# Two chains side by side in the second pass of a gated delta layer: a head's first two steps beside the preceding head's last two, and the block inversions in six sets

## The chip, the cores and the metric

The program runs on one core of a Trainium2 chip, all in float32. The time is microseconds of device time of that core for one execution; lower is better. Engines are PE (TensorE matmuls), PEld (its weight loads), DVE (VectorE), ACT (ScalarE), POOL (GpSimd) and SP (SyncE, which here only issues transfers; its rows are called SPq). Each engine works through its own list in order, and a wait on a semaphore holds back all that stands behind it on that engine.

## The reference, cut to what matters

Four layers run on 512 latent and 256 context tokens. The second is a gated delta layer, and the change is in the part of it that computes this, for both directions:

```python
    lmat = jnp.where(strict, jnp.einsum('bhnid,bhnjd->bhnij', kb, kc) * decay, 0.0)
    a = lmat + jnp.eye(CHUNK, dtype=f32)
    sol = lax.linalg.triangular_solve(a, rhs, left_side=True, lower=True, unit_diagonal=True)
    ...
    def step(S, inp):
        w_i, u_i, qd_i, kd_i, a_i, gl_i = inp
        v_new = u_i - jnp.einsum('bhck,bhkv->bhcv', w_i, S)
        o_i = jnp.einsum('bhck,bhkv->bhcv', qd_i, S) + jnp.einsum('bhij,bhjv->bhiv', a_i, v_new)
        S = S * gl_i[..., None, None] + jnp.einsum('bhck,bhcv->bhkv', kd_i, v_new)
        return S, o_i
```

The kernel takes chunks of 128 tokens: 8 key heads, each with 2 value heads, 2 directions d, and 6 steps s (two over the context, which give no output, then four over the latent tokens).

## The kernel before

**Two passes.** `gdn_heads` first goes over all 48 steps and writes the triangular matrices to memory: `nt` (for each half head, three steps) and its diagonal 32x32 blocks `nb`; it also writes the masked products `at` and the keys `kt`. The second pass runs the recurrence. Between them each 128x128 triangle is inverted in three levels.

**Level 1, POOL.** `load(i)` brings in the 96 diagonal blocks of one head, one to a partition; 60 small instructions on each set (L1940, L1942) invert all of them at once, L1952 turns them, and two transfers (L1954) write them as `xa` and `xb`. There are 8 sets.

**Levels 2 and 3, PE and ACT, by half heads** (hh = 0 to 15, steps 3hh to 3hh+2). PE makes `blocks32(hh)` (L2008), ACT keeps them (`keep32`); PE `blocks64(hh)` (L2020, L2024), ACT `keep64`; PE `cross64(hh)` (L2033), ACT `keep_cross`; PE `whole(hh)` (L2042), ACT `keep_whole`. `blocks32(hh)` needs the 18 transfers of `fin_load(hh)` (L1817 to L1827: off-diagonal parts of `nt` and blocks of `xa`, `xb`, into buffers of hh modulo 2). `blocks64(hh)` needs also the 8 transfers of `diag_load(hh)` (L1839: the diagonal blocks, into `XT[hh % 2]`). SP issues both for all half heads but 0 and 1, whose diagonal blocks POOL loads. `fin_load(hh)` waits until `cross64(hh - 2)` is through (`f6` at hh - 1). `diag_load(hh)` waits until the last `values` of half head hh - 2, which read the same `XT`, is through.

**A step of the recurrence** (i, s), each time for d = 0 and 1: PE multiplies keys by state into `PA` (L2107, from step 1 on); DVE makes the residual R (L2384); PE `values` (L2081) into `PB`; ACT scales it to VW (L2146); PE `grow` (L2099); DVE updates the state S (L2399, or L2397 at step 0). In the four output steps there are also `asked` (L2093), VN (a second copy by ACT of `PB`), the attended product (L2133) and `outputs` on DVE (L2368, L2370, L2376). After a head come the squares (ACT L2242), `means`, `normed` (DVE L2353) and `outward` (eight transposes L2052 on PE and two copies on ACT). There is one S, R, VW and VN, so a head's step 0 stands behind the preceding head's step 5.

The level work is written between the steps by k3 = n modulo 3 of step n: `blocks32(hh+1)` at 0, `blocks64(hh+1)` and `cross64(hh+1)` at 1, `whole(hh+1)` at 2. SP's order there is written out too: at k3 = 0 `diag_load(hh+1)`, at k3 = 1 `fin_load(hh+2)`, and between them one `load_at` for an output step (L1868) and one `load_kt` a head (L1858).

Of the kernel before, what the change touches and what calls it, by code (L numbers as in the profile page):

```python
# [25 lines left out]
HEADS = 8  # L26
# [1688 lines left out]
def gdn_heads(c, qkv, cols, at, gain):  # L1715
# [13 lines left out]
    XT = [half(cut(u, 1536 * n, 1536)) for n in range(2)]  # L1729
    NTA = [cut(u, 3072, 2304), cut(tmp, 0, 2304)]  # L1730
    NT = [half(x[:, 0:1536]) for x in NTA]
    S, R, VW, VN = (cut(u, 3072 + 512 * n, 512).rearrange("p (d v n) -> p d v n", d=2, v=2) for n in range(4))
# [6 lines left out]
    H = flat(c.h[:, :, :])  # L1739
    mats = lambda x, w: x.rearrange("p (u n) -> p u n", n=w)  # L1740
# [5 lines left out]
    NB = [cut(ring, 1024 * n, 1024)[0:96].rearrange("p (r c) -> p r c", r=32) for n in range(2)]  # L1746
    XTR = cut(ring, 2048, 1024)[0:96].rearrange("p (r c) -> p r c", r=32)
    prod = cut(ring, 3072, 256)[0:96]
# [16 lines left out]
    PA, PB = ([bank(2 * k + d) for d in range(2)] for k in range(2))  # L1765
# [12 lines left out]
    kt_out, kt_in, fin_in, xt_in, xt_first = (  # L1778
        [sem(f"{w}{n}") for n in range(2)] for w in ("kt_out", "kt_in", "fin_in", "xt_in", "xt_first"))
    nb_in, xw = ([sem(f"{w}{n}") for n in range(8)] for w in ("nb_in", "x_out"))  # L1780
    chain, turned = sem("solve"), sem("solved")
    zeroed, h_back = sem("zeroed"), sem("h_back")
    f5, f5_k, fx, fx_k, f6, f6_k, fy, fy_k = (sem(n) for n in ("v5", "v5_kept", "x5", "x5_kept", "v6", "v6_kept", "x6", "x6_kept"))
    ks, r, vn, vw, vc, sn, st, qs, oq, av, oav = (
        sem(n) for n in ("ks", "r", "vn", "vw", "vc", "sn", "st", "qs", "oq", "av", "oav"))
# [3 lines left out]
    per6 = lambda i, s, d: 2 * (6 * i + s) + d + 1  # L1789
    per5 = lambda i, s, d: 2 * (5 * i + s) + d + 1  # L1790
# [5 lines left out]
    order = [(i, s) for i in range(HEADS) for s in range(GDN_STEPS)]  # L1796

# [5 lines left out]
    with c.block() as block:  # L1803
        if True:
            def fin_load(sp, hh):

                i, h = hh // 2, hh % 2
                sp.wait_ge(xw[i], 32)
# [20 lines left out]
            def diag_load(sp, hh):  # L1829

                i, h = hh // 2, hh % 2
                sp.wait_ge(xw[i], 32)
                done = (xt_in if hh >= 2 else xt_first)[hh % 2]
                if hh >= 2:
                    sp.wait_ge(vn, per6(*order[3 * (hh - 1) - 1], 1))
                for b in range(4):
                    of = slice(32 * b, 32 * b + 32)
                    for d, k in ((0, "xb"), (1, "xa")):
                        sp.dma_start(six(XT[hh % 2][of, d])[:, :, 32 * b:32 * b + 32],  # L1839
                                     c.gdn[k][i, h, 1 - d, :, b, :].rearrange("u (r n) -> r u n", r=32)).then_inc(done, 16)  # L1840

        @block.sync
        def _(sp):
# [8 lines left out]
            def load_kt(i):  # L1852

                if i >= 2:
                    sp.wait_ge(sn, per5(i - 2, 4, 1))
# [45 lines left out]
            sp.wait_ge(f6, 16)  # L1901
            sp.dma_start(c.h[:, :, 0:LAT], c.spill[:, :, 0:LAT]).then_inc(h_back, 16)
# [5 lines left out]
        def _(pool):  # L1908
# [9 lines left out]
            def load(i):  # L1918

                for h in range(2):  # L1920
                    pool.wait_ge(ntw[2 * i + h], 80)
                if i >= 2:
                    pool.wait_ge(xw[i - 2], 32)
                pool.dma_start(NB[i % 2].rearrange("p r c -> p (r c)"), c.gdn["nb"][i].rearrange("h d u b n -> (h d u b) n")
                               ).then_inc(nb_in[i], 16)
# [8 lines left out]
            for i in range(HEADS):  # L1934
                x = NB[i % 2]
                pool.wait_ge(nb_in[i], 16)
                for j in range(1, 31):
                    n = 31 - j
                    y = prod[:, 0:n * j].rearrange("p (r c) -> p r c", r=n)
                    step(P_.tensor_tensor(y, x[:, j + 1:32, j:j + 1].broadcast_to([96, n, j]),  # L1940
                                          x[:, j:j + 1, 0:j].broadcast_to([96, n, j]), ALU.mult))
                    step(P_.tensor_tensor(x[:, j + 1:32, 0:j], x[:, j + 1:32, 0:j], y, ALU.add))  # L1942
                    if j == 16 and i + 1 < HEADS:
                        load(i + 1)
                    if (i, j) == (1, 14):
                        diag_load(pool, 0)
                    elif (i, j) == (2, 6):
                        diag_load(pool, 1)
                step(P_.memset(x.rearrange("p r c -> p (r c)")[:, 0:1024:33], 1.0))
                if i:  # L1950
                    pool.wait_ge(xw[i - 1], 32)
                step(P_.tensor_copy(XTR, x.rearrange("p r c -> p c r")))  # L1952
                for k, of in (("xa", x), ("xb", XTR)):
                    pool.dma_start(c.gdn[k][i].rearrange("h d u b n -> (h d u b) n"), of.rearrange("p r c -> p (r c)")).then_inc(xw[i], 16)  # L1954
            pool.wait_ge(xw[HEADS - 1], 32)

        @block.tensor
        def _(pe):
# [52 lines left out]
            def blocks64(hh):  # L2011

                n, F = hh % 2, place(hh)
                x = XT[n]
                pe.wait_ge(f5_k, hh + 1)
                pe.wait_ge((xt_in if hh >= 2 else xt_first)[n], 128 * max(1, hh // 2))
# [19 lines left out]
            def whole(hh):  # L2036

                x, F = XT[hh % 2], place(hh)
# [6 lines left out]
            def outward(i, v):  # L2045

                pe.wait_ge(unit, i + 1)
                pe.wait_ge(oq, 8 * min(i + 2, HEADS))
                if i == HEADS - 1:
                    pe.wait_ge(kept_o, 2 * i - 1 + v)  # L2050
                for t in range(4):
                    last = nc.tensor.transpose(bank(4 + v, 128, 128 * t), o_sum[i % 2][:, t, v, :], c.ident[:, :])  # L2052
# [22 lines left out]
            def values(n, d):  # L2075

                i, s = order[n]
                if s:
                    pe.wait_ge(r, per5(i, s - 1, d))
                for v in range(2):  # L2080
                    last = mm(PB[d][:, 128 * v:128 * v + 128], XT[n // 3 % 2][:, d, n % 3, v, :],  # L2081
                              R[:, d, v, :] if s else value(i, v, chunk[d][s]), start=True, stop=True)
                last.then_inc(vn, 1)

            def asked(n, d):

                i, s = order[n]
                m, t = 4 * i + s - 2, chunk[d][s]
                if m >= 2:
                    pe.wait_ge(oq, 2 * (m - 1))  # L2090
                if i >= 2 and d == 0 and s < 4:
                    pe.wait_ge(kept_o, 2 * (i - 2) + s - 1)
                mm(PQ(m, d), qkv[:, i, 128 * t:128 * t + 128], S[:, d].rearrange("p v n -> p (v n)"), start=True, stop=True).then_inc(qs, 1)  # L2093

            def grow(n, d):

                i, s = order[n]
                pe.wait_ge(vw, per5(i, s, d))
                mm(PA[d][:, 256:512], KT[i % 2][:, chunk[d][s], :], VW[:, d].rearrange("p v n -> p (v n)"), start=True, stop=True  # L2099
                   ).then_inc(sn, 1)  # L2100
            for n, (i, s) in enumerate(order):
                hh, k3 = n // 3, n % 3
                if s:
                    for d in range(2):
                        pe.wait_ge(st, per5(i, s - 1, d))
                        t = chunk[d][s]
                        mm(PA[d][:, 0:256], qkv[:, 8 + i, 128 * t:128 * t + 128], S[:, d].rearrange("p v n -> p (v n)"),  # L2107
                           start=True, stop=True).then_inc(ks, 1)
                if hh + 1 < 16:
                    (blocks32, blocks64, whole)[k3](hh + 1)  # L2110
                if k3 == 0:
                    pe.wait_ge(fy_k, hh + 1)
                if s == 0:
                    pe.wait_ge(kt_in[i % 2], 16 * (i // 2 + 1))
                values(n, 0)
                if s >= 2:
                    asked(n, 0)
                values(n, 1)
                if s < 5:
                    grow(n, 0)  # L2120
                if s >= 2:
                    asked(n, 1)
                if s < 5:
                    grow(n, 1)
                if s >= 2:
                    m = 4 * i + s - 2
                    pe.wait_ge(at_in[m % 4], 16 * (m // 4 + 1))
                    if m:
                        pe.wait_ge(oav, 2 * m)
                    for d in range(2):  # L2130
                        pe.wait_ge(vc, per4(i, s - 2, d))
                        for v in range(2):
                            last = mm(PO(d)[:, 128 * v:128 * v + 128], AT_in[m % 4][:, d, v, :], VN[:, d, v, :], start=True, stop=True)  # L2133
                        last.then_inc(av, 1)
                if s == 1 and i >= 2:
                    outward(i - 2, 0)
                    outward(i - 2, 1)
                if k3 == 1 and hh + 1 < 16:
                    cross64(hh + 1)
# [1721 lines left out]
```

## Time and profile before

| | us |
|---|---|
| median of 3 runs (4189.4 to 4211.54) | 4194.78 |
| the profiled execution | 4194.11 |
| its span, first to last instruction | 4192.3 |
| second pass, first `values` to the end of the last attended product (from the span's start) | 1601.7 to 1893.3 |
| mean granted TensorE clock, as a share of 2.4 GHz | 0.967 |

Rows of the timeline give start and duration in us, engine, line, operation, output<-input, shape and how many were merged; a bracket gives the idle time of the engine before it and what ended it. PE shows two rows for each float32 matmul, so 24 matmuls stand as x48. The duration of a merged row runs to the end of its last instruction; since instructions are pipelined, the distance from one row's start to the next one's is what the work takes of the engine.

### The profile page before, as it was taken

How to read it: one execution, taken by the hardware profiler on the slowest of the kernel's cores; microseconds unless marked ns; L12 is line 12 of the kernel's file. 1: busy time of each engine (PE TensorE's matmuls, PEld its weight loads, DVE VectorE, ACT ScalarE, POOL GpSimd, SP SyncE). 2: the span in 40 equal slices, each digit the busy share in tenths (PEclk: the TensorE clock that was granted, in tenths of full speed). 3: DMA queues.
4: the chain of work that ended last, by engine and by line, in shares of the span. 5: the costliest groups of instructions: out<-in, count | busy, mean ns of one | idle time of the engine just before them, and what ended most of it. 6: DMA issues, size and time to landing. Idle time of an engine off the chain costs nothing. (4 is left out here: it accounts for less than half of the span.)

```text
span 4192.3 us, 53471 instructions
## 1 busy us (share of the span) xinstructions
PE 3870.7 (92%) x19878; PEld 2820.9 (67%) x19878; DVE 2551.6 (61%) x4594; ACT 1205.3 (29%) x2519; POOL 1304.3 (31%) x1515
## 2 busy tenths in 40 slices
PE   8899999999999797888999999989999989669998
PEld 4577555555555586777888886568755566668887
DVE  7634899652488884557688876645534428923354
ACT  3155310101222484652121112128611221341112
POOL 1175399200000068820000094849000111530001
PEclk9999999999999899999999999999999999879999
DMA  4542366331111076544345554523011375882222
GB/s 171 196 112 90 122 179 186 116 112 62 58 70 50 21 226 164 118 98 163 129 154 177 173 165 127 154 61 114 19 53 63 124 257 191 246 237 93 76 86 76
DMA packets 287968, 533.16 MB, mean 127 GB/s; under 512 B 177024, under 2 KB 184064, under 8 KB 263424
## 3 DMA queue, kind: packets, MB, share of 16 engines
q1 hardware_dynamic: 216736, 344.70, 25.5%
q0 software_dynamic: 53312, 180.00, 14.3%
q10 hardware_dynamic: 17696, 5.56, 0.6%
q8 instruction: 131, 2.15, 0.2%
q14 instruction: 93, 0.76, 0.1%
HBM read 430.01 MB, written 100.01 MB: 126 GB/s over the span
## 5 line engine op out<-in xcount | busy, mean ns | idle before, releaser
L570 PE MATMUL P<-hu,ring 128*128 128x384 f32 (+1 forms) x2448 | 743.0, 457 | 6.0 <-PEq L849 3.6
L570 PEld LDWEIGHTS P<-hu,ring 128*128 128x128 f32 x2448 | 465.5, 190 | 258.7 <-issue 5.8
L887 PE MATMUL P<-area,ring 128*128 128x256 f32 (+1 forms) x1880 | 484.4, 413 | 29.5 <-PEq L2605 16.0
L887 PEld LDWEIGHTS P<-area,ring 128*128 128x128 f32 x1880 | 356.1, 191 | 147.8 <-issue 38.4
L570 PE MATMUL P<-area,ring 128*128 128x256 f32 (+1 forms) x1584 | 443.2, 432 | 3.7 <-DVE area L733 3.0
L570 PEld LDWEIGHTS P<-area,ring 128*128 128x128 f32 x1584 | 301.7, 191 | 127.9 <-issue 5.4
L887 PE MATMUL P<-area,hu 128*128 128x256 f32 (+1 forms) x1104 | 297.2, 424 | 5.5 <-DVE hu L1010 5.5
L1147 POOL TENSOR_TENSOR fold<-mod,vec 128x16 f32<-128x16 f32 (+1 forms) x5 | 10.1, 2018 | 862.6 <-DMA s_fb<-area 365.0
L887 PEld LDWEIGHTS P<-area,hu 128*128 128x128 f32 x1104 | 209.3, 190 | 84.2 <-DVE hu L1010 7.7
L3010 DVE SCALAR_TENSOR_TENSOR area<-area 128x1024 f32<-128x1024 f32 x124 | 189.6, 1529 | 17.4 <-ACT area L3086 15.3
L2478 POOL TENSOR_TENSOR area<-area 128x512 f32<-128x512 f32 (+2 forms) x98 | 177.1, 1807 | 7.7
L570 PE MATMUL P<-hu 128*128 128x384 f32 x504 | 172.0, 491 | 7.9 <-DVE hu L723 5.8
L2476 POOL TENSOR_TENSOR area<-area 128x512 f32<-128x512 f32 (+2 forms) x104 | 165.8, 1595 | 33.9 <-DMA area<-in_s_bn 30.5
L1133 POOL TENSOR_TENSOR hu<-tmp 128x768 f32<-128x768 f32 (+1 forms) x4 | 6.3, 1564 | 504.3 <-ACT tmp L1125 504.3
L1407 PE MATMUL P<-area 128*128 128x256 f32 (+2 forms) x480 | 155.4, 428 | 7.6 <-PEq L373 5.3
L2477 POOL TENSOR_TENSOR area<-area 128x512 f32<-128x512 f32 (+2 forms) x104 | 162.2, 1559 | 0.0
L1429 PE MATMUL P<-tmp,area 128*128 128x128 f32 x1152 | 152.4, 275 | 0.0
L2747 PE MATMUL P<-hu,ring 128*128 128x512 f32 (+1 forms) x448 | 147.8, 491 | 1.9 <-ACT area L2834 1.9
L570 PEld LDWEIGHTS P<-hu 128*128 128x128 f32 x504 | 96.3, 192 | 77.4 <-DVE hu L723 6.6
L626 ACT ACTIVATE tmp<-P 128x384 f32<-128x384 f32 (+1 forms) x153 | 66.8, 448 | 256.9 <-PE P L570 256.9
L1429 PEld LDWEIGHTS P<-tmp,area 128*128 128x128 f32 x1152 | 140.0, 192 | 0.4 <-ACT tmp L1455 0.2
L3648 DVE SCALAR_TENSOR_TENSOR stat<-tmp,area,stat 128x510 f32<-128x510 f32 (+1 forms) x224 | 133.9, 634 | 4.5
(495 smaller groups left out, 7193.4 us busy)
## 6 DMA issues: line engine op xcount, KB each, us to landing
ring<-in_w_ffn_in SPq DMA_DIRECT2D x44, 1024.0 KB, 4.8
area<-in_w_mod SPq DMA_DIRECT2D x70, 512.0 KB, 3.5
ring<-s_c POOLq DMA_DIRECT2D x18, 1152.0 KB, 9.4
stat<-in_w_mod SPq DMA_DIRECT2D x40, 512.0 KB, 3.4
s_c<-area POOLq DMA_DIRECT2D x32, 576.0 KB, 3.2
ring<-in_w_ffn_out SPq DMA_DIRECT2D x24, 704.0 KB, 4.1
area<-s_b POOLq DMA_DIRECT2D x16, 1024.0 KB, 6.0
hu<-s_c POOLq DMA_DIRECT2D x14, 1152.0 KB, 9.7
```

What stands on the lines that cost most here:

```text
L570: last = mm(to, col(a, k), b[:, k, :], start=fresh and k == 0, stop=k == q - 1, skip_group_check=True)
L626: copy = lambda o, i: nc.scalar.activation(o, i, ACT.Copy)
L887: last = mm(to, a[:, 128 * k:128 * k + 128], b[k], start=fresh and k == 0, stop=k == q - 1, skip_group_check=True)
L1147: gp.tensor_tensor(c.fold[:, 0, :, 0:e], mods(self.base + 8), col(gain), ALU.mult)
L1407: last = nc.tensor.matmul(S[n % 2][:, a:b], q(i, j, t), k(i, j, key, key + b - a), start=True, stop=rope is None, skip_group_check=window)
L1429: last = nc.tensor.matmul(O[n % 2], v(i, j, key), probT[:, n % 2, b * 128:b * 128 + 128], start=b == 0, stop=b == len(tiles) - 1)
L2476: tt(out, re_, a, ALU.mult)
L2477: step(tt(tmp, im_, b, ALU.mult))
L2478: step(tt(out, out, tmp, ALU.add if sign > 0 else ALU.subtract))
L2747: last = nc.tensor.matmul(pair_of(g, j)[:, a:b], w(j, k), c.u[:, k, a:b], start=k == 0, stop=k == KD - 1)
L3010: return c.nc.vector.scalar_tensor_tensor(out=junk, in0=weights, scalar=1.0, in1=c.view(CONDS, 2, D)[:, cc % 2, :], op0=ALU.mult, op1=ALU. ...
L3648: ins = vec_fn.scalar_tensor_tensor(out=acc[:, lo:hi], in0=tmp[:, lo + sh:hi + sh], scalar=taps[:, j, sh + 2:sh + 3], in1=acc[:, lo:hi], o ...
```

## The change

**Stages.** The second pass runs over stages k = -2 to 31. `main(k)` is output step (k // 4, k % 4 + 2). `ahead(k)` is step 0 or 1 of the next head, present when k % 4 is 2 or 3. So stages with k % 4 of 0 and 1 hold one step (s = 2, 3), and those with 2 and 3 hold two (s = 4 beside the next head's 0, s = 5 beside its 1). S, R, VW and VN exist twice, by the head's parity, and so do the semaphores of their chain. `PA` and `PB` of one head parity and direction share one bank, and `grow` therefore also waits for VN (`vc`).

**Level work.** With q = k // 2, even stages hold `whole(q+1)` ahead of the main step's `values`, and `blocks32(q+2)` behind all values. Odd stages hold `blocks64(q+2)` and `cross64(q+2)` in these places. `XT` has a third buffer (zeroed by DVE after the first pass, semaphore `third`).

**SP.** Before the stages it issues `fin_load(2)` and `diag_load(2)`. In even stages it issues `diag_load(q+2)` for half heads 3 to 10, in odd ones `fin_load(q+4)`. POOL issues `diag_load` for half heads 11 to 15 once its sets are done. The wait of `fin_load(hh)` on `f6` is as it was.

**POOL.** The same 768 blocks are taken in 6 sets of 128, with the same instructions on 128 partitions in place of 96. A set crosses head boundaries: set 0 needs half heads 0 to 2.

**Other places.** `outward` goes through the banks of its head's parity, and step 0 of a head waits for the copies of the outward before it there (`kept_o`). All eight squares of a head stand in one piece on ACT at the end of stage k % 4 = 0.

```diff
-            for n, (i, s) in enumerate(order):
-                hh = n // 3
-                if s % 3 == 0 and 1 <= hh < 15:
-                    diag_load(sp, hh + 1)
-                if s >= 2 and 4 * i + s + 1 < 32:
-                    load_at(4 * i + s + 1)
-                if s % 3 == 1 and hh + 2 < 16:
-                    fin_load(sp, hh + 2)
-                if s == 5 and i + 2 < HEADS:
-                    load_kt(i + 2)
+            fin_load(sp, 2)
+            diag_load(sp, 2)
+            for k in STAGES:
+                q = k // 2
+                if 3 <= k + 3 < 4 * HEADS:
+                    load_at(k + 3)
+                if k % 2 == 0 and 3 <= q + 2 < BY_POOL:
+                    diag_load(sp, q + 2)
+                if k % 2 and 3 <= q + 4 < 16:
+                    fin_load(sp, q + 4)
+                if k % 4 == 3 and k // 4 + 2 < HEADS and k >= 0:
+                    load_kt(k // 4 + 2)
...
-            pool.wait_ge(xw[HEADS - 1], 32)
+            pool.wait_ge(xw[SETS - 1], 32)
+            for hh in range(BY_POOL, 16):
+                diag_load(pool, hh)
...
+            for k in STAGES:
+                q, now, soon = k // 2, main(k), ahead(k)
+                if now:
+                    asks(*now)
+                if soon and soon[1]:
+                    asks(*soon)
+                if k % 2 == 0 and 1 <= q + 1 < 16:
+                    whole(q + 1)
+                elif k % 2 and 1 <= q + 2 < 16:
+                    blocks64(q + 2)
+                if now:
+                    i, s = now
+                    values(i, s, 0)
+                    asked(k, i, s, 0)
+                    values(i, s, 1)
+                    if s < 5:
+                        grow(i, s, 0)
+                    asked(k, i, s, 1)
+                    if s < 5:
+                        grow(i, s, 1)
+                    if s == 4 and i:
+                        outward(i - 1, 0)
+                        outward(i - 1, 1)
+                if soon:
+                    values(*soon, 0)
+                    values(*soon, 1)
+                if k % 2 == 0 and 1 <= q + 2 < 16:
+                    blocks32(q + 2)
+                elif k % 2 and 1 <= q + 2 < 16:
+                    cross64(q + 2)
+                if now:
+                    attended(k, *now)
+                if soon:
+                    grow(*soon, 0)
+                    grow(*soon, 1)
```

Two places show what moved. The first is SP's list, near the start of the second pass. In the kernel before, the last two of `fin_load(3)`'s 18 transfers are followed by one `load_at` (L1868), one `load_kt` (L1858) and the first of `diag_load(3)` (L1839). Names in brackets are semaphores under the names of their first use; the first on L1839 stands for `vn` here.

```order
L1826 DMA hu<-gdn_nt 64x6x64
L1827 DMA hu<-gdn_nt 64x6x64
L1868 DMA ring<-gdn_at 128x512 [waits open_mod_in7_18]
L1858 DMA area<-gdn_kt 128x768 [waits open_mod_in1_12]
L1839 DMA hu<-gdn_xb 32x6x32 [waits open_weights_9,ln1_0_rooted_116]
L1839 DMA hu<-gdn_xa 32x6x32
```

In the changed kernel the last two of `fin_load(3)` (L1834, L1835) are followed by two `load_at` (L1881) and then by `fin_load(4)` (from L1825 on); the first name on its first row stands for `f6`.

```order
L1834 DMA hu<-gdn_nt 64x6x64
L1835 DMA hu<-gdn_nt 64x6x64
L1881 DMA ring<-gdn_at 128x512 [waits open_ctx_in4_39,open_s5_act_61]
L1881 DMA area<-gdn_at 128x512 [waits open_mod_in15_26]
L1825 DMA hu<-gdn_nt 32x6x32 [waits open_conds_in_5,open_w_in3_46,ln1_0_centred_119]
L1826 DMA hu<-gdn_nt 32x6x32
L1827 DMA hu<-gdn_xa 32x6x32
L1828 DMA hu<-gdn_xb 32x6x32
```

And `diag_load(3)` (L1852) comes behind the 18 transfers of `fin_load(4)`:

```order
L1834 DMA hu<-gdn_nt 64x6x64
L1835 DMA hu<-gdn_nt 64x6x64
L1881 DMA area<-gdn_at 128x512 [waits open_mod_in15_26]
L1852 DMA hu<-gdn_xb 32x6x32 [waits open_mod_in4_15,ln1_0_centred_119]
L1852 DMA hu<-gdn_xa 32x6x32
L1852 DMA hu<-gdn_xb 32x6x32
```

So a half head's diagonal blocks stood ahead of the next half head's `fin_load` and now stand behind it; this order holds for half heads 3 to 10.

The second place is PE, stage 3 of the changed kernel: step 5 of head 0 beside step 1 of head 1. `hu` and `tmp` in the rows are the two chains. L2104 multiplies keys by state, L2046 and L2050 are `blocks64(3)`, L2119 is `values`, L2128 `asked`.

```order
L2104 MATMUL P<-hu,area 128x256 [waits open_mod_in10_21] x2
L2104 MATMUL P<-tmp,area 128x256 [waits open_mod_in11_22] x2
L2046 MATMUL P<-hu,ring 32x32 [waits k_up_mod_landed0_72,mla_out_whole_142]
L2046 MATMUL P<-hu,ring 32x32 x23
L2050 MATMUL P<-ring,hu 32x32 x12
L2119 MATMUL P<-hu 128x128 [waits open_mod_in0_11]
L2119 MATMUL P<-hu 128x128
L2128 MATMUL P<-hu,area 128x256 [waits open_mod_in14_25]
```

And the same in the kernel before, step 1 of head 1, where the level work of the same half head stands: L2020 and L2024 are `blocks64(3)`, L2081 `values`, L2099 `grow`, L2033 `cross64(3)`.

```order
L2020 MATMUL P<-hu,ring 32x32 x23
L2024 MATMUL P<-ring,hu 32x32 x12
L2081 MATMUL P<-hu 128x128 [waits open_lam_in_8]
L2081 MATMUL P<-hu 128x128
L2081 MATMUL P<-hu 128x128 [waits open_lam_in_8]
L2081 MATMUL P<-hu 128x128
L2099 MATMUL P<-hu,area 128x256 [waits open_vecs_in_10] x2
L2033 MATMUL P<-hu 64x64 [waits mla_out_whole_142]
```

The two steps that stood behind one another are one stage now, and `blocks64`, with its wait for the transfers, stands ahead of the values of both heads.

## Rows read from the trace of the kernel before

**Rows 1.** Busy time by stretch (columns: window, length, PE, PEld, DVE, ACT, POOL, PEclk, DMA).
```profile
1602.00:1893.00 291.00, 255.03 (x3608) 206.25 (x3607) 153.95 (x529) 170.83 (x566) 186.46 (x355) 0.97 0.48 113
1790.00:1795.00 5.00, 5.00 (x62) 3.81 (x53) 0.85 (x4) 2.41 (x8) 4.45 (x8) 0.50 0.49 96
```

**Rows 2.** Waits of the stretch 1602 to 1905: total us, times, longest.
```profile
PEld P L2008 <- issue: 14.1, 11, 3.8
PE P L2008 <- DMA hu<-gdn_nt: 11.6, 6, 3.6
PEld P L2020 <- issue: 9.3, 15, 2.0
```

**Rows 3.** Timeline of PE, steps 3 to 5 of head 4.
```profile
1768.15 1.03 PE L2107 MATMUL P<-hu,area 128*128 128x256 f32 x4
...
1770.22 0.60 PE L2093 MATMUL P<-hu,area 128*128 128x256 f32 x2
1770.65 0.61 PE L2081 MATMUL P<-hu 128*128 128x128 f32 x4
...
1773.40 1.03 PE L2107 MATMUL P<-hu,area 128*128 128x256 f32 x4
1774.36 0.61 PE L2020 MATMUL P<-hu,ring 128*32 128x32 f32 x47
...
1779.99 0.92 PE L2033 MATMUL P<-hu 128*64 128x64 f32 x24 [0.80 <-ACT hu L2146]
1780.83 1.13 PE L2107 MATMUL P<-hu,area 128*128 128x256 f32 x4
...
1789.79 0.87 PE L2008 MATMUL P<-hu 128*32 128x32 f32 x48 [3.61 <-DMA hu<-gdn_nt]
1790.59 2.08 PE L2081 MATMUL P<-area,hu 128*128 128x128 f32 x8
```

**Rows 4.** Timeline of ACT, the same stretch: squares, then copies for step 4.
```profile
1773.67 0.31 ACT L2242 ACTIVATE area<-stat 128x128 f32<-128x128 f32 x1
...
1774.11 0.31 ACT L2242 ACTIVATE area<-stat 128x128 f32<-128x128 f32 x1
...
1777.43 2.50 ACT L2146 ACTIVATE hu<-P 128x256 f32<-128x256 f32 x8
```

**Rows 5.** Timeline of SP's queue: one fin_load, its load_at, one diag_load.
```profile
1753.73 0.38 SPq L1817 DMA_DIRECT2D hu<-gdn_nt  x1
...
1763.12 0.63 SPq L1827 DMA_DIRECT2D hu<-gdn_nt  x1
1763.79 0.61 SPq L1868 DMA_DIRECT2D ring<-gdn_at  x1
1766.09 0.31 SPq L1839 DMA_DIRECT2D hu<-gdn_xb  x1
...
1769.34 0.44 SPq L1839 DMA_DIRECT2D hu<-gdn_xa  x1
```

**Rows 6.** SP's last diag_load issue for half head 5, and PE's blocks64(5) behind it.
```profile
1680.72 0.74 SPq L1839 DMA_DIRECT2D hu<-gdn_xa  x1
1683.54 0.60 PE L2020 MATMUL P<-hu,ring 128*32 128x32 f32 x47 [1.61 <-DMA hu<-gdn_xa]
```

**Rows 7.** Start of the pass: SP's last transfer of fin_load(2) and PE's blocks32(2).
```profile
1618.22 0.63 SPq L1827 DMA_DIRECT2D hu<-gdn_nt  x1
1621.92 0.87 PE L2008 MATMUL P<-hu 128*32 128x32 f32 x48 [3.18 <-DMA hu<-gdn_nt]
```

**Rows 8.** POOL's turning copy of the 8 sets (first and last start at the end).
```profile
L1952 POOL COPY ring<-ring x8: 1975/1991/2030, 1529.5 to 1813.9; 96x1024 f32<-96x1024 f32 x8
```

**Rows 9.** PE: the last cross64, and the last attended product of the pass.
```profile
1871.58 0.92 PE L2033 MATMUL P<-hu 128*64 128x64 f32 x24 [0.29 <-ACT hu L2146]
...
1892.14 1.13 PE L2133 MATMUL P<-hu,ring 128*128 128x128 f32 x8 [0.23 <-DVE stat L2376]
```

**Rows 10.** SP's first row behind that cross64 (L1902, which waits for it).
```profile
1872.54 0.55 SPq L1902 DMA_DIRECT2D hu<-spill  x1
```

More of the change, by code:

```diff
@@ L1831, in diag_load @@
                 i, h = hh // 2, hh % 2
[L1832 to L1835, printed above, removed]
+                for g in sets_of(hh):
+                    sp.wait_ge(xw[g], 32)
+                done = (xt_first if hh < 3 else xt_in if hh < BY_POOL else xt_last)[hh % 3]
+                if hh == 2:
+                    sp.wait_ge(third, 1)
+                elif hh > 2:
+                    i, s = order[3 * (hh - 2) - 1]
+                    sp.wait_ge(vn[i % 2], per6(i, s, 1))
+                    i = hh // 2
                 for b in range(4):
@@ L2073, in _ @@
             pe.wait_ge(made, 48)
[L2075 to L2111, printed above, removed]
+            def asks(i, s):
+                p = i % 2
+                for d in range(2):
+                    pe.wait_ge(st[p], per5(i, s - 1, d))
+                    t = chunk[d][s]
+                    mm(PA[p][d], qkv[:, 8 + i, 128 * t:128 * t + 128], S[p][:, d].rearrange("p v n -> p (v n)"),
+                       start=True, stop=True).then_inc(ks[p], 1)
@@ L2135, in _ @@
[L2135 to L2139, printed above, removed]
-            for i in range(HEADS - 2, HEADS):
-                for v in range(2):
-                    outward(i, v)
+                    pe.wait_ge(kt_in[p], 16 * (i // 2 + 1))
+                    if i >= 2:
+                        pe.wait_ge(kept_o, 2 * (i - 2) + 2)
+                else:
+                    pe.wait_ge(r[p], per5(i, s - 1, d))
@@ L2144, in _ @@
+            for v in range(2):
+                outward(HEADS - 1, v)
         @block.scalar
@@ L2280, in _ @@
-            i = HEADS
-            squares(i - 1, range(4))
-            for v in range(2):
-                outward(i - 2, v)
-            act.wait_ge(mean, i)
+                            last = copy(VW[p][:, d, v, :], PB[p][d][:, 128 * v:128 * v + 128], scale=col(i, 3, s, d, v))
+                        last.then_inc(vw[p], 1)
+                    if s >= 2:
+                        copy(VN[p][:, d], pair(PB[p][d])).then_inc(vc, 1)
+            for k in STAGES:
+                q, now, soon = k // 2, main(k), ahead(k)
+                if k == 1:
+                    act.wait_ge(ntw[15], 80)
+                if now:
+                    weighted(*now)
+                if k % 2 == 0 and 1 <= q + 1 < 16:
+                    keep_whole(q + 1)
+                elif k % 2 and 1 <= q + 2 < 16:
+                    if q + 2 == 2:
+                        act.wait_ge(third, 1)
+                    keep64(q + 2)
+                i = k // 4
+                if k % 4 == 2 and i >= 1:
+                    outward(i - 1, 0)
+                    outward(i - 1, 1)
+                if soon:
+                    weighted(*soon)
+                if k % 2 == 0 and 1 <= q + 2 < 16:
+                    keep32(q + 2)
+                elif k % 2 and 1 <= q + 2 < 16:
+                    keep_cross(q + 2)
+                if k % 4 == 0 and i >= 1:
+                    squares(i - 1, range(4))
+                elif k % 4 == 1 and i >= 1:
+                    act.wait_ge(mean, i)
+                    nc.scalar.activation(rs, rs, ACT.Sqrt).then_inc(root, 1)
@@ L2337, in _ @@
                     masked(i + 1)
+            for m in (2, 3):
+                dve.wait_ge(at_out[m], 16 * 8)
+            V.memset(XT[2].rearrange("p d s v n -> p (d s v n)"), 0.0).then_inc(third, 1)
             dve.wait_ge(ntw[14], 80)
@@ L2405, in _, with residuals @@
-            outputs(47)
-            normed(HEADS - 2)
+            def residuals(i, s):
+                p = i % 2
+                for d in range(2):
+                    dve.wait_ge(ks[p], per5(i, s - 1, d))
+                    for v in range(2):
+                        last = stt(out=R[p][:, d, v, :], in0=PA[p][d][:, 128 * v:128 * v + 128], scalar=col(i, 1, s, d, v),
+                                   in1=value(i, v, chunk[d][s]), op0=ALU.mult, op1=ALU.add)
+                    last.then_inc(r[p], 1)
@@ new lines, in _ @@
+            for k in STAGES:
+                now, soon, i = main(k), ahead(k), k // 4
+                if k == 1:
+                    dve.wait_ge(ntw[15], 80)
+                if now:
+                    residuals(*now)
+                if soon and soon[1]:
+                    residuals(*soon)
+                if k >= 1:
+                    outputs(k - 1)
+                if k % 4 == 1 and i >= 1:
+                    means(i - 1)
+                elif k % 4 == 2 and i >= 1:
+                    normed(i - 1)
+                if now and now[1] < 5:
+                    grown_states(*now)
+                if soon:
+                    grown_states(*soon)
```

230 lines of the change are left out of this document (107 added, 123 removed).

## The prediction

> **What bounds the kernel now.** The time per stretch comes first, for the second pass alone: of 291 us PE is busy 255, ACT 171, DVE 154 [rows 1]. So PE carries the pass, but 36 us of it are idle. The waits say where: in the view of its weight loads they add up to 14.1 us at `blocks32` and 9.3 at `blocks64`, 23.4 together, and where the matmul's view names what ended them, it is a transfer into `hu` [rows 2]. PE's timeline shows the rest: a step in which no transfer is late takes 1773.40 - 1768.15 = 5.25 us and has no gap, one with `blocks64` and `cross64` 1780.83 - 1773.40 = 7.43 us with a gap of 0.80 for ACT, and behind the 3.61 us gap at `blocks32(10)` eight rows of `values` take 2.08 us where four take 0.61 [rows 3], at a granted clock of 0.50, the 1.2 GHz level [rows 1]. The transfers are late because SP is slow to issue, not because they are large: 18 issues take 1763.75 - 1753.73 = 10.0 us, one `load_at` 0.61, 8 issues 1769.78 - 1766.09 = 3.7 [rows 5]. That is 15 us with the second `load_at`, of the 18.2 us that a half head has (291.6 / 16). SP is nearly full, and the change to its order decides this case.
>
> **What the stages give by themselves.** I lay PE's work by the starts in the timeline: 1770.65 - 1770.22 = 0.43 us for each 256-column product [rows 3] (two 128-column ones the same), so 0.86 for each of keys, values, asked, grow and attended over both directions; `blocks32` 0.56, `blocks64` 0.92, `cross64` and `whole` 0.85 each, `outward` 1.04. The head has 5 + 6 + 4 + 5 + 4 = 24 of the first kind, 20.6 us, 6.4 of level work and 1.04: 28 us of the 36.4 it now takes. The stages can't reach 28, since ACT answers about 0.7 us after `values`, VN now stands between VW and `grow` (0.26 a direction), and more waits lie in PE's list:
> - k % 4 = 0: PE's work 5.7, the VN wait 0.4: 6.2 us.
> - k % 4 = 1: eight squares in one piece on ACT (0.44 each [rows 4], 3.5 us) delay VW by about 1 us, then `cross64` stands in front of the attended product and waits for ACT's copies and the six of `keep64` (2.50 us for the eight copies [rows 4]): 9.6 us.
> - k % 4 = 2: work 8.7, of which step 0 of the next head waits 1 us for the two `outward` copies, and 0.6 more: 10.3 us.
> - k % 4 = 3: work 8.2, `cross64` again waits 1.4 and the state of the next head 0.4: 10.0 us.
>
> The sum is 36.1 a head. Six serial steps with their late transfers cost 36.4, so the overlap alone would give 8 x 0.3 = 2 us; the two stages at the front cost what steps 0 and 1 of head 0 cost now. If ACT never kept PE waiting it would be 28 a head, 67 us less.
>
> **POOL.** A set is the same 60 instructions whether 96 or 128 partitions are used, so I take its duration as it is: (1813.9 - 1529.5) / 7 = 40.6 us [rows 8]. Set 0 starts half a head, 7.3 us, later (it needs half head 2) and is written near 1544, just ahead of SP's first use at 1546. The last is ready near 1745 in place of 1817. POOL is not waited for in either kernel. If 128 partitions took a third longer, 54 us a set, sets 1 to 4 would still be ahead of the slowed pass. Nothing is gained by it directly.
>
> **The loop that the new order closes.** SP's list is now fin(q+4), diag(q+3), fin(q+5) and so on. `fin_load(q+4)` waits for `f6`, that is `cross64(q+2)`, which PE does in stage 2q+1. Behind it in the same queue stands `diag_load(q+3)`, without which `blocks64(q+3)` in stage 2q+3 can't start; and `cross64(q+3)`, six us behind, releases the next round. Before, `fin_load` found its wait long fulfilled, since the same `cross64` was three steps older. One round now is:
> - start of `cross64` to SP's next issue: 1872.54 - 1871.58 = 0.96 [rows 9, 10];
> - 18 issues: 10.0 here; the 14 in the stretch run from 9.7 to 12.7, and I take 10.4;
> - one `load_at` 0.7, and every second round a `load_kt` of 0.45, 0.25 on average;
> - 8 issues: 3.7 here; the others run to 5.1 (the first, 6.7), middle 4.6, which I take;
> - landing: 1683.54 - 1681.46 = 2.1 from the end of the last issue to `blocks64` [rows 6] (others 1.5 to 3.2);
> - `blocks64` to `cross64`: 1779.99 - 1774.36 = 5.63 [rows 3]; at the half clock about 7.0, and 6.5 in the stage where VW falls away: 6.5.
>
> Sum 25.5 us a half head. Without the loop PE would be at `blocks64` 14 us after `cross64` by way of stage k % 4 = 2 and 10.3 by way of stage 0, where the loop needs 19.0: so it binds every time, with 5 and 8.7 us idle. Gaps of 3.6 and 3.2 us were each followed by the half clock [rows 3, 7], which is why I take the slow values for the last term. Even all low ends (9.7, 3.7, 1.5, full clock 5.2) give 22 us, above the 18.0 of the laid stages. The high ends give 29.
>
> **The sum.** `fin_load(2)` ends as before, 1618.85 [rows 7], so stage 0 waits for it as step 3 did, to 1621.9. Then SP: `diag_load(2)` 6.7, `fin_load(3)` 9.9, two `load_at` 1.3: `fin_load(4)` starts at 1636.9. With 10.4 + 0.7 + 4.6 + 2.1, `blocks64(3)` starts at 1654.7 and `cross64(3)` at 1661.2. Seven more rounds bring `diag_load(10)`, the last that SP issues: 1661.2 + 7 x 25.5 = 1839.7 for `cross64(10)`. It stands at 1779.99 now [rows 3]: **+59.7 us**. From there POOL, long free, loads half heads 11 to 15 and waits only for `values` two stages older (8 issues of 0.57 us, 4.6), so the loop is open: 1.8 us for the end of stage 17, 10.3 + 10.0 for 18 and 19, 2 x 36.1 for heads 5 and 6, 21.8 for head 7, which has no next: 116.1. Before, 1893.3 - 1780.0 = 113.3 [rows 3, 9]. **+2.8 us**. The tail behind the last product (squares, norm, `outward`) stays. DVE's zeroing of the third buffer delays the first state by some 1.7 us, hidden in the wait for `fin_load(2)`. Together +62.5 us on the profiled execution's 4194.1, which is as good as the median 4194.8: **4257 us**, 1.5% slower.
>
> The Trainium skill's page "DMA: Bandwidth & Descriptors" (Anatomy of one DMA) says that a DMA's semaphore wait is done by the issuing sequencer before dispatch, so that a queue behind it is held; SP's rows agree as far as they go, for the row behind `cross64` starts 0.96 us after it [rows 9, 10]. The same page's rules for kernel authors advise to issue a DMA early and wait late, so that its fixed cost is hidden. By that rule the third `XT` and the two stages of lead would remove the waits of rows 2, 23 us and the half clock behind them: near 4163 us. That result is rival 1.
>
> **Rivals.**
> 1. The overlap works and the loop is not closed, because transfers are issued early enough (SP reaches each `fin_load` late, or the issue cost falls when the queue isn't full). Then 23 us of waits [rows 2] and some 8 us of half clock (three stretches like that of [rows 1]) go, if the new waits on ACT are hidden by the second chain: 4163. It would need 18 + 8 issues in under 9 us, against 13.7 to 17 measured. 4%. By the stages as laid, without late transfers, 4192, no change: 3%.
> 2. The loop binds but cheaply: low ends, 22 to 23 us a round, and the clock recovers. `cross64(10)` at 1658 + 7 x 22.5 = 1815, and stages of 34 us a head later: +29, 4223. For it: `fin_load` took 9.7 to 10 where POOL was silent. 12%.
> 3. The loop and more: stages 18 to 31 also run slow, since ACT's long pieces and `cross64` in front of the attended product give PE gaps of over 2 us, which [rows 3] shows may halve the clock; 40 us a head there and 27 a round: 1663 + 189 = 1852, then 126: +85, 4279. 15%.
> 4. POOL takes a third longer on 128 partitions and its set 0 delays the first pass by up to 11 us; on top of the loop 4268. 3%.
>
> My forecast has 63%. **Range** 4222 to 4286: it takes in rivals 2 to 4 and leaves out rival 1. **Chances:** a measurement of this kernel can tell about 0.5%, 21 us, from no change. Faster by more 0.04, within 0.05, slower by more 0.91.
>
> **What would show it.** The SP timeline: first issue of each `fin_load` 1 us behind the start of a `cross64`, with SP idle before it, from half head 5 to 12; `blocks64` (L2046) idle for a transfer 5 to 9 us in stages 3 to 17 and not from stage 19 on; L2046 starts 24 to 27 us apart; granted clock near 0.8 in that stretch; `cross64(10)` near 1840 and the last attended product near 1956. If `blocks64` doesn't wait for a transfer, or the period is under 20 us, the central step is wrong. If the last heads take under 34 us each, my reading of ACT's waits is too dark; over 39, too bright.

## The result and the profile after

The changed kernel takes 4263.06 us (median of 4, 4261.99 to 4268.37) against 4196.7 for the kernel before, measured beside it: a ratio of 1.0162 with a 95% interval of 1.0149 to 1.0175, so 66 us slower. The profiled execution has a span of 4260.2 us against 4192.3, +67.9, and a mean granted clock of 0.961 against 0.967.

Busy time by stretch of the changed kernel, as [rows 1]: the same window of 291 us, then the stretch in which SP loads XT, then the one in which POOL does (columns: window, length, PE, PEld, DVE, ACT, POOL, PEclk, DMA share, GB/s).
```profile
1602.00:1893.00 291.00, 216.16 (x3015) 177.81 (x3014) 118.74 (x411) 137.65 (x448) 143.68 (x268) 0.89 0.39 92
...
1640.00:1840.00 200.00, 141.06 (x1920) 116.84 (x1918) 77.79 (x269) 90.92 (x300) 97.42 (x181) 0.87 0.36 84
...
1840.00:1960.00 120.00, 97.96 (x1314) 80.51 (x1312) 64.03 (x221) 68.98 (x234) 17.85 (x32) 0.98 0.29 74
```
PE was idle 36 us of the first window before and is idle 75 us of it now. No engine has taken over: all are less busy than in [rows 1], and the DMA share has fallen from 0.48 to 0.39. That is the picture of a chain of waits. The waits from 1600 to 1975 name it (as [rows 2]: us in total, times, longest), PEld's first, then PE's:
```profile
PEld P L2046 <- issue: 54.9, 15, 9.2
PEld P L2059 <- ACT hu L2188: 16.8, 15, 1.5
PEld P L2119 <- issue: 8.0, 7, 1.2
...
PE P L2046 <- DMA hu<-gdn_xa: 49.3, 9, 8.8
PE P L2059 <- ACT hu L2188: 12.3, 14, 1.1
```
Of the waits at `blocks32`, 14.1 us in [rows 2], 1.9 are left, one wait at the start of the pass (its transfers end at 1617.4 there): this is what the change promises. Those at `blocks64` (L2020 there, L2046 here), 9.3 us before, are 54.9. One round of the loop, first on PE, with the granted clock of the stretch behind the wait:
```profile
1683.73 0.92 PE L2059 MATMUL P<-hu 128*64 128x64 f32 x24 [0.76 <-ACT hu L2188]
...
1703.87 0.87 PE L2046 MATMUL P<-hu,ring 128*32 128x32 f32 x48 [5.88 <-DMA hu<-gdn_xa]
...
1704.00:1710.00 6.00, 6.00 (x91) 5.58 (x91) 0.00 (x0) 2.06 (x7) 5.10 (x12) 0.53 0.37 147
...
1710.58 0.63 PE L2059 MATMUL P<-hu 128*64 128x64 f32 x14 [0.27 <-ACT hu L2188]
```
and on SP's queue (the answer to [rows 5]):
```profile
1684.74 0.30 SPq L1825 DMA_DIRECT2D hu<-gdn_nt  x1
...
1694.37 0.63 SPq L1835 DMA_DIRECT2D hu<-gdn_nt  x1
1695.04 1.35 SPq L1881 DMA_DIRECT2D area<-gdn_at  x1
1696.50 0.37 SPq L1852 DMA_DIRECT2D hu<-gdn_xb  x1
...
1699.90 0.44 SPq L1852 DMA_DIRECT2D hu<-gdn_xa  x1
1700.38 0.44 SPq L1881 DMA_DIRECT2D ring<-gdn_at  x1
1711.59 0.30 SPq L1825 DMA_DIRECT2D hu<-gdn_nt  x1
```
`cross64` starts at 1683.73 and `fin_load` 1.01 us behind it. Its 18 issues take 10.3 us, `load_at` follows, the eight issues for XT (L1852) end at 1700.34, and `blocks64` starts 3.5 us later with 5.88 us of idle PE ahead of it. The 6 us from there run at 0.53 of full clock, nearly all at the 1.2 GHz level, and 6.7 us on stands the next `cross64`, 1.01 us behind which SP issues again. Between 1700.8 and 1711.6 SP has nothing to do: it waits for PE, and then PE waits for it.

### The profile page after: what moved, and what is told of

Read it like the earlier page. It is cut to its first block and busy times, and to the rows that moved or that the text cites. A ratio compares the mean times of both kernels' runs of the same rounds, so it can differ in the third digit from the quotient of the medians.

```text
span 4260.2 us, 53361 instructions
## 1 busy us (share of the span) xinstructions
PE 3882.6 (91%) x19878; PEld 2834.3 (67%) x19878; DVE 2555.0 (60%) x4595; ACT 1205.6 (28%) x2519; POOL 1260.1 (30%) x1425
## 3 DMA queue, kind: packets, MB, share of 16 engines
q0 software_dynamic: 54496, 180.98, 14.1%
## 5 line engine op out<-in xcount | busy, mean ns | idle before, releaser
L3073 DVE SCALAR_TENSOR_TENSOR area<-area 128x1024 f32<-128x1024 f32 x124 | 189.5, 1529 | 17.6 <-ACT area L3149 15.4
```

Of the source, the lines that this page charges most:

```text
L3073: return c.nc.vector.scalar_tensor_tensor(out=junk, in0=weights, scalar=1.0, in1=c.view(CONDS, 2, D)[:, cc % 2, :], op0=ALU.mult, op1=ALU. ...
```

## Experiments

All runs below, except where their edit says otherwise, start from the changed kernel. The kernel before took 4194.9 to 4197.5 us beside them.

### 1. XT's transfers one stage earlier

```diff
-                if k % 2 == 0 and 3 <= q + 2 < BY_POOL:
-                    diag_load(sp, q + 2)
+                if k % 2 and 3 <= q + 3 < BY_POOL:
+                    diag_load(sp, q + 3)
                 if k % 2 and 3 <= q + 4 < 16:
                     fin_load(sp, q + 4)
```


> The changed kernel with one edit in SP's list: in an odd stage, diag_load(q+3) is issued ahead of fin_load(q+4), in place of one stage later and behind it. Theory A (the loop cross64, fin_load, diag_load, blocks64, cross64 costs the time): seven rounds from cross64(3) to cross64(10) took 176 us in the changed kernel, 25.1 each; from stage 19 on, where the loop is open, a half head takes 18.3. So 7 x 6.8 = 48 us go: about 4215 us, no wait of blocks64 on a transfer over 1 us after stage 3, clock near full in the pass. Theory B (the stages themselves cost it: cross64 ahead of the attended product, ACT's long pieces, the shared banks): the wait only moves to another place and the time stays near 4260.

Measured: 4204.97 us (4196.91 to 4215.41), ratio 1.0018 (1.0005 to 1.0032). Waits and busy time of this kernel, views as above:
```profile
PEld P L2059 <- ACT hu L2188: 18.9, 15, 1.4
PEld P L2046 <- issue: 9.6, 15, 4.6
...
1640.00:1840.00 200.00, 172.27 (x2640) 142.01 (x2638) 105.74 (x368) 121.67 (x401) 111.90 (x206) 1.00 0.45 106
```
Two lines of order, with the same issues, transfers and engines, take away 58 of the 66 us. That is more than the 48 that I expected: in the profiled execution the seven rounds give 47.8 of it, `cross64(3)` starts another 6.9 sooner (1649.66), and what is behind `cross64(10)` takes 119.0 us as before; the last 3 us arise behind the pass. The wait at `blocks64` falls from 54.9 to 9.6 us, with no wait for XT behind stage 1, a round from 25.1 to 18.3 us (`cross64(3)` to `cross64(10)`: 128.0 / 7), and the granted clock of the stretch rises from 0.87 to 1.00. The loop is shown as the cause. What is left is not faster than the kernel before: a head takes 36.6 us against 36.4, and the largest wait is now `cross64` for ACT's copies, twice a head.

### 2. A third of fin_load behind XT's transfers

```diff
                 if k % 2 and 3 <= q + 4 < 16:
-                    fin_load(sp, q + 4)
+                    fin_load(sp, q + 4, (0,))      # the first 12 issues
+                if k % 2 == 0 and 3 <= q + 3 < 16:
+                    fin_load(sp, q + 3, (1,))      # X5 and far, 6 issues
```
(Part 0 is the `near`, `x_lead` and `x_tail` loop; part 1 what follows it.)

> The changed kernel with one edit: of fin_load's 18 issues the last 6 (X5 and far) stand behind XT's 8 instead of ahead of them. Theory A (the loop of the closed stretch is the sum of the issues between a cross64 and the next blocks64 on SP's queue): fin_load takes 8.9 to 10.3 us for 18, so 6 of them are 3.0 to 3.4 us; each of the 7 rounds from cross64(3) to cross64(10) falls from 25.1 to about 21.9 us, and the time by 21 to 24 us, to 4239 to 4242 us. The wait of blocks64 for XT shrinks by as much but does not go. Theory B (what the first experiment took away was the traffic of fin_load in front of XT's transfers, or the landing, which 12 issues cause nearly as well as 18): rounds of 24 to 25 us, 4255 to 4263 us.

Measured: 4228.59 us (4220.14 to 4235.3), ratio 1.0081 (1.0064 to 1.0097). Rounds of 24 to 25 us, as by theory B, are ruled out; theory A holds in its direction, but 34 us were gained where 21 to 24 were expected. Rounds are 20.7 us on average. Their parts, as means over the seven rounds from `cross64(3)` to `cross64(10)`, worked out from the timelines of PE and SP:

| part of a round, us | predicted | changed kernel | this one |
|---|---|---|---|
| `cross64` to SP's first issue | 0.96 | 1.02 | 1.02 |
| `fin_load`, 18 issues (12 here) | 10.4 | 9.67 | 6.44 |
| `load_at`, `load_kt`, gaps | 0.95 | 1.26 | 0.86 |
| XT's 8 issues | 4.6 | 4.32 | 4.19 |
| to `blocks64` | 2.1 | 2.12 | 2.24 |
| `blocks64` to next `cross64` | 6.5 | 6.73 | 5.93 |
| sum | 25.5 | 25.1 | 20.7 |

The six issues are worth 3.23 us a round, as priced. The rest comes mostly from the last line: PE idles less ahead of `blocks64`, and in every second round it runs on at full clock. In this kernel, a gap of 0.41 us and the stretch behind it read
```profile
1726.86 0.60 PE L2050 MATMUL P<-hu,ring 128*32 128x32 f32 x47 [0.41 <-DMA hu<-gdn_xa]
...
1727.00:1731.50 4.50, 3.69 (x92) 3.35 (x87) 2.05 (x8) 2.42 (x8) 3.95 (x8) 1.00 0.48 116
```
and `cross64` comes 4.84 us behind `blocks64` there, where the changed kernel takes 6.15 to 6.71 us in the same stage of a head. (`blocks64` is L2050 in this kernel. In the other odd stage, where ACT has the squares ahead of its copies, the distance is 6.5 us at full clock too, in experiment 1, against 6.5 to 7.2 in the changed kernel.) So a shorter wait pays twice. The expectation left out two things: the clock, which gives some 0.8 us a round or 6 in all, and the rounds on the way to `cross64(3)`, which starts at 1649.4 in place of 1656.5, another 7. The profiled execution was the fastest of the four (4220.14 us), so these parts add up to 38 us, more than the 34 by which the median fell. In every second round the wait is down to 0.4 us or nothing, where I had expected it to stay: there the loop and the stages' own length are about even.

### 3 and 4. Where POOL takes over

```diff
-    BY_POOL = 11
+    BY_POOL = 8          # in the other kernel: 16, never
```


> The changed kernel with BY_POOL = 8: POOL issues the diagonal blocks of half heads 8 to 15, SP only those of 3 to 7. Theory A: three rounds of the loop fewer, 3 x 6.8 = 20 us less: about 4243. Theory B: no difference, 4263.

> The changed kernel with BY_POOL = 16: SP issues the diagonal blocks of all half heads from 2 on, so that the loop is closed to the end. Theory A: five rounds more at 25.1 in place of 18.3, 34 us more: about 4297, and blocks64 waits 3 to 9 us in every odd stage. Theory B: no difference, 4263.

Measured: 4239.19 us (4237.65 to 4243.19), ratio 1.0105 (1.0089 to 1.0122), for POOL from half head 8, and 4283.1 us (4280.32 to 4284.54), ratio 1.0207 (1.0189 to 1.0224), for never. In the medians that is -24 and +20 us. In the first, rounds are 25.7 us up to `cross64(7)` at 1761.04 and then 17.6, 19.0 and 17.6. In the second, `cross64(10)` and `cross64(14)` start at
```profile
1834.89 0.92 PE L2059 MATMUL P<-hu 128*64 128x64 f32 x24 [1.09 <-ACT hu L2188]
...
1928.70 0.92 PE L2059 MATMUL P<-hu 128*64 128x64 f32 x24 [0.88 <-ACT hu L2188]
```
That is 23.5 us a round with POOL silent, so the loop runs on as long as SP feeds it. By the distances between these products, three rounds moved to POOL take 54.2 us in place of 72.2, and four moved to SP 93.8 in place of 73.3: 6.0 and 5.1 us for each. The rest of the 24 us of the first median does not lie in the pass, which ends 17.1 us sooner. The 4297 that I expected counted five rounds and the 25.1 of the busy stretch; there are four, since `diag_load(15)` has no `fin_load` ahead of it, and they are shorter. With this the switch at half head 11 in the changed kernel is seen for what it is: the place where the loop opens.

### 5. The six sets alone, in the kernel before

```diff
-            for i in range(HEADS):
-                x = NB[i % 2]
-                pool.wait_ge(nb_in[i], 16)
+            for g in range(SETS):
+                x = NB[g % 2]
+                pool.wait_ge(nb_in[g], 16)
...
```
(with the buffers, loads and stores on 128 partitions as in the change)

> The kernel before with one part of the change alone: the block inversions in six sets of 128, the second pass as it was. Theory A: POOL is not waited for, a set takes the same 40.6 us, so the time is that of the kernel before within 5 us (4192 to 4202); the last turning copy stands near 1740 in place of 1814. Rival: a set of 128 takes a third longer, 54 us, set 0 comes late for SP's first fin_load and the first pass grows by up to 11 us: 4205 to 4208.

Measured: 4190.32 us (4186.93 to 4196.73), ratio 0.9989 (0.9979 to 0.9998). The turning copy of the sets in the changed kernel, the row that answers to [rows 8]:
```profile
L1971 POOL COPY ring<-ring x6: 1940/1986/2010, 1537.2 to 1743.5; 128x1024 f32<-128x1024 f32 x6
```
(1743.5 - 1537.2) / 5 = 41.3 us a set, against 40.6 on 96 partitions: a third more blocks for 2% more time. POOL's last set is done 69 us sooner (its copy starts at 1744.7 in this run, at 1813.9 in the kernel before), and the time shows that nobody had waited for it; a gain of 0.1%, if any.

### 6. cross64 behind the attended product

On top of experiment 1, in PE's program:
```diff
-                elif k % 2 and 1 <= q + 2 < 16:
-                    cross64(q + 2)
                 if now:
                     attended(k, *now)
+                if k % 2 and 1 <= q + 2 < 16:
+                    cross64(q + 2)
```


> The queue's order of the first experiment (XT's transfers issued one stage earlier, ahead of fin_load's) and, beside it, in PE's program cross64 behind attended in the odd stages instead of ahead of it. In the profile of the first experiment cross64 has an idle of 1.01 and 0.99 us ahead of it in each head, each time for the copies that close the chain before it; attended depends on nothing as fresh. Theory A (the gap is a place where PE has no other ready work): with attended between them the two gaps go, 2.0 us a head, over 7 to 8 heads 14 to 16 us: 4189 to 4191 us, just under the kernel before (4194.9). Theory B (the copies on ACT, not PE's order, set the pace of a stage, so the gap only moves to the next product that needs a copy): 4203 to 4207 us, as the first experiment, with 1 us gaps ahead of grow or attended instead.

Measured: 4192.13 us (4185.73 to 4194.77), ratio 0.9988 (0.9978 to 0.9997). Theory A: `cross64` stands without a gap from half head 3 on, and two rounds take 34.9 us in place of 36.6. By the ratios it is 13 us faster than experiment 1, a little under the 14 to 16 expected.

### 7 and 8. The squares split, and that once more

On top of experiment 6, ACT takes the squares of steps 1 and 2 of the output in stage k % 4 = 3, of 0 and 3 in stage k % 4 = 0:
```diff
+                if k % 4 == 3 and k > 0:
+                    squares(i, (1, 2))
                 if k % 4 == 0 and i >= 1:
-                    squares(i - 1, range(4))
+                    squares(i - 1, (0, 3))
```


> As the kernel with cross64 behind attended, and the eight squares of a head on ACT in two groups of four: those of the outputs that are complete early in the stage before, the other four where all eight stood. In the profiles so far grow waits 1.34 to 1.49 us for ACT in the one stage of a head in which ACT has the eight squares ahead of its copies. Theory A (ACT's order makes that gap): it shrinks to under 0.5 us and a head is 1.0 to 1.4 us shorter, 7 to 11 us in all under the kernel with cross64 behind attended: 4179 to 4184 us if that one is at 4190. Theory B (four squares are as bad in the earlier stage as eight in the later one, since that stage's own copies wait behind them): the same time as the kernel with cross64 behind attended, within 3 us, with a new gap ahead of a product of the earlier stage.

> The kernel with the split squares once more, unchanged, in five rounds, to narrow its interval against the kernel before (ratio so far 0.9967, interval 0.9953 to 0.9981). Expected if the first measurement holds: 4180 to 4184 us, ratio 0.996 to 0.997 with an upper end under 0.999. If it was a lucky set of executions: 4185 to 4192 us and an interval that reaches 1.

Measured: 4181.82 us (4178.24 to 4191.16), ratio 0.9967 (0.9953 to 0.9981), and again 4184.47 us (4177.19 to 4192.78), ratio 0.9968 (0.9956 to 0.9979). It beats both kernels, by 0.3% and 1.9%. Busy time, and PE around `outward`, in the first of the two:
```profile
1640.00:1840.00 200.00, 186.94 (x2868) 154.04 (x2867) 113.22 (x398) 134.77 (x448) 120.69 (x221) 1.00 0.49 116
...
1740.02 0.67 PE L2136 MATMUL P<-tmp,area 128*128 128x256 f32 x2 [0.20 <-ACT tmp L2188]
...
1741.41 1.04 PE L2075 MATMUL P<-ident,tmp 128*128 128x128 f32 x8
1743.46 1.13 PE L2119 MATMUL P<-area,hu 128*128 128x128 f32 x8 [1.01 <-ACT area L2188]
```
Two rounds take 33.8 us ((1855.00 - 1652.29) / 6). PE is busy 187 of 200 us at full clock, so little of the pass is left to gain by removing waits in this order. The largest gap left is 1.01 us a head: `outward`'s transposes use a bank of the chain whose step 0 comes next, and `values` waits until ACT has copied them out. I left it, since DVE writes what they transpose (1.22 us from 1739.93) just before they start.

### 9. All of XT by SP, with the order mended

Experiment 7's kernel with
```diff
-    BY_POOL = 11
+    BY_POOL = 16
```


> The kernel with the split squares, with XT of the last five half heads loaded by SP too instead of by POOL. In the changed kernel the same step made the time 20 us longer, since each further round waited for SP's list of issues. Theory A (with XT ahead of fin_load the list is issued in some 14 us, inside the 16.9 us that PE takes for a round, so it no longer matters who issues): 4180 to 4184 us, no wait ahead of blocks64 in the last five rounds. Theory B (SP's total of issues is what costs, in whatever order): the last five rounds grow from 16.9 to over 20 us, 4195 to 4200 us.

Measured: 4182.05 us (4175.4 to 4191.57), ratio 0.9967 (0.9956 to 0.9977): no difference from experiment 7, with no wait ahead of `blocks64` in the last five rounds; the one of half head 12 reads
```profile
1793.31 0.61 PE L2046 MATMUL P<-hu,ring 128*32 128x32 f32 x47
```
The edit that cost 20 us in experiment 4 costs nothing here. SP's total of issues is the same in both; only what stands behind what differs. Theory A holds.

## Why the prediction was right

Forecast 4257, measured 4263. The mechanism, its place and its end were as told. The signs named for it came, two of them at the edge: the starts of `blocks64` are 23.3 to 27.3 us apart (24 to 27 named), its waits in stages 3 to 17 are 2.9 to 8.8 us (5 to 9), and the granted clock of the stretch is 0.87 (near 0.8). The terms compare as follows.

- **POOL and the lead.** A set takes 41.3 us, predicted 40.6; the last is written near 1746, predicted 1745; not waited for (experiment 5).
- **The start of the loop.** `cross64(3)` at 1656.54, predicted 1661.2, so 4.7 us early; `blocks64(3)` at 1649.85 (row below) where I had 1654.7, of which 3 us had arisen by the start of `fin_load(4)` (1633.90, predicted 1636.9): `diag_load(2)` took 3.9 us, and I had taken the 6.7 of the slow row.
- **The round.** 25.1 us, predicted 25.5. By parts the table above: `fin_load` was priced 0.7 too high (I leaned to the 12.7 of a single row), `load_at` and its gaps 0.3 and the last part 0.2 too low. Seven rounds: 2.8 us.
- **Behind the loop.** From `cross64(10)` to the end of the last attended product 1951.33 - 1832.34 = 119.0 us, predicted 116.1. The stages from 18 on take 10.5, 9.8 and 36.6 a head where I laid 10.3, 10.0 and 36.1; head 7's end takes the other 1.7. That the sum of a head came within 0.5 us is partly luck, since two errors in it cancel. I had laid 28.0 us of work and 8.1 of waits; in the head from 1854.51 to 1891.14, at full clock, the trace has PE busy 31.5 of 36.6 us and so idle 5.1. The work was laid too low: [rows 3] themselves give 5.25 us for a step without a gap, which less 0.56 for `blocks32` is 4.7 for the five products that I laid at 4.3. (By their parts the works of stages 2 and 3 add up to 8.5 and 7.8, where I wrote 8.7 and 8.2.) The gaps stand where I had put them, 1 us ahead of `cross64`, 1.3 ahead of `grow` for the squares, 1 ahead of step 0 for `outward`:
```profile
1649.85 0.87 PE L2046 MATMUL P<-hu,ring 128*32 128x32 f32 x48 [4.77 <-DMA hu<-gdn_xa]
...
1832.34 0.92 PE L2059 MATMUL P<-hu 128*64 128x64 f32 x24 [1.09 <-ACT hu L2188]
...
1841.21 1.13 PE L2119 MATMUL P<-area,hu 128*128 128x128 f32 x8 [1.01 <-ACT area L2188]
...
1851.37 0.92 PE L2059 MATMUL P<-hu 128*64 128x64 f32 x24 [1.01 <-ACT hu L2188]
...
1866.45 0.67 PE L2136 MATMUL P<-tmp,area 128*128 128x256 f32 x2 [1.34 <-ACT tmp L2188]
...
1950.20 1.13 PE L2146 MATMUL P<-tmp,ring 128*128 128x128 f32 x8 [0.23 <-issue]
```
- **The pass in all.** Its last attended product ends 58.1 us later than in [rows 9] (1951.33 against 1893.27), predicted 62.5: -4.7 for the start, -2.8 for the rounds, +2.9 behind them.
- **What the sum left out.** The span grew by 67.9, so 10 us arise behind the pass, in stages that the change does not touch. The pass alone would have given 4252, and 4263 came out: that the whole came within 6 us of the forecast is in part luck, since two misses of opposite sign cancel. Most of the 10 us, 7, stands in a late layer (before at L2803, after at L2866), whose products from the first to the last take 152.2 us before and 159.0 after. One of its waits for ACT alone is 9.0 us longer:
```profile
PE P L2803 <- ACT tmp L2834: 8.8, 1, 8.8
```
in the kernel before, against, in the changed one,
```profile
PE P L2866 <- ACT tmp L2897: 17.8, 1, 17.8
```
The two runs of one and the same kernel (experiments 7 and 8) agree to 0.4 us at the end of the pass (1880.1 and 1879.8), are 3.4 us apart at the first product of this line and 6.2 at its last (3736.9 against 3743.1). So a difference of that size appears behind the pass without a change; over the profiled executions of all the kernels here the products of this line take 151.6 to 160.7 us. Whether the changed order has a share in the rest stays open: in the medians, too, the changed kernel and seven of the nine runs of the experiments lie 1.8 to 11.4 us above what the shift of their pass gives, experiments 7 and 8 at -2.5 and 1.0.
- **Rival 1** (the loop is not closed because issues come early enough) asked for 18 + 8 issues in under 9 us; they took 14.0. The Trainium skill's page "DMA: Bandwidth & Descriptors", in its rules for kernel authors, advises to issue early and wait late. Experiment 1 bears this out and shows its limit: a transfer counts as issued early only if nothing that waits late stands ahead of it in its queue. The Trainium skill's page "Trainium Kernel Development and Optimization" (Key Constraints) adds that issuing from several engines only saves the sequencer's issue time. Here that time was what mattered while the loop was closed (experiments 3 and 4: 5 to 6 us a round), and nothing once it was open (experiment 9).
- **Rivals 2 to 4.** Rival 2 (a cheap loop, the clock recovers) had rounds of 22.5 us; they took 25.1, at a lowered clock behind the gaps. Rival 3 (the last stages slow too) had 40 us a head there; they take 36.6 at full clock, with no gap over 1.5 us. It leaned on [rows 3] for gaps of over 2 us, but the gap in those rows is 3.61 us, ahead of `blocks32(11)`, not (10) as I wrote. Rival 4 (POOL a third slower) falls with the 41.3 us a set. The passage on what bounds the kernel sets eight rows of `values` at the half clock (2.08 us) beside four at the full one (0.61); the fair comparison is with eight, which take 1.16 us (at 1642.79 in the kernel before).

The overlap itself, with the queue mended, brought no gain (experiment 1), as the 36.1 us for the laid stages against 36.4 had said. It became one only when PE's order put ready work in front of `cross64`, which waits for ACT (experiment 6), and ACT's squares were spread (experiment 7).

## What to carry to other kernels

When work moves to an earlier stage, write out each issuing queue as a list of waits and issues, and look for a wait on a product that needs, a round later, a transfer standing behind that wait: the loop's length is the issues between them and PE's work that closes it. Fewer issues shortened it here (experiment 2), a second issuing engine opened it from the half head on that it took over (experiment 3), and their order alone opened it throughout (experiment 1); once it was open, their engine made no difference (experiment 9). A shorter idle time of TensorE may pay twice, since behind gaps of some microseconds the rows show the lower clock. And here interleaving two chains paid only once products that were ready stood directly in front of the one that waits for a copy.

## What the runs showed of the hardware

- An issue on SP's queue comes every 0.48 us in undisturbed stretches (eight in 3.76 us), for XT's as for most of `fin_load`'s transfers; the slowest `fin_load` of the loop averages 0.57 (18 in 10.3), the slowest `diag_load` 0.73 (8 in 5.8); POOL's own issue of the same transfers takes 0.57.
- The second issue behind SP's wait for `cross64` (L1826) took 0.44, 1.59, 0.84, 1.35, 1.35, 0.44 and 0.44 us in the seven rounds, where the third took 0.44. I have no cause for it.
- GpSimd does the same instructions on 128 partitions in 41.3 us a set as on 96 in 40.6.
- Behind TensorE's gaps of 2.9 to 8.8 us in the loop the granted clock of the next 5 to 6 us averages 0.51 to 0.74, so at least part of them runs at the 1.2 GHz level; behind gaps of 0.4 us (experiment 2) and with gaps of 1.0 us (experiment 1) it is 1.00, as it is behind a single gap of 1.74 us (experiment 2, `blocks64(3)`).
